# Prompt attention: the first softmax's reciprocal moves from a product over the map into the turn of the mixed weights

### What is the reference?

```python
s = jnp.einsum('bqhmd,bkhmd->bhmqk', qi, k).astype(F32) * scale
s = jnp.where(kpos[None, :] <= qpos[:, None], s, -jnp.inf)
pr = jax.nn.softmax(s, axis=-1)
att = pr[:, :, 0] - lam * pr[:, :, 1]
return jnp.einsum('bhqk,bkhe->bqhe', att.astype(v.dtype), v)
```

### What does the change do?

In `mix`, the product of map 0 by its reciprocal goes away. In its place VectorE makes a 128x128 diagonal matrix: the identity, each row scaled by the reciprocal of that query's first sum, in a new tile `scale` with two buffers. The coefficient of map 1 takes the first sum as a second factor, so that map 0 plus the coefficient times map 1 is the mixed map before its common factor. The turn of each block is then no transpose by the identity but a matrix product with the diagonal, which turns the block and scales its columns at once. The turn has a second wait, for the diagonal; the mix no longer waits for the scaling.

```diff
@@ attention
+        scale = st.sb("scale", [P, 2, P])
@@ turn(u), TensorE
+                    pe.wait_ge(scaled, u + 1)
                     pe.wait_ge(mixed, u + 1)
...
-                            last = pe.transpose(TB[r][:, (b - 4 * r) * P:(b - 4 * r + 1) * P], pr[0][u % 2][:, b * P:(b + 1) * P],
-                                                K.ident)
+                            last = pe.matmul(TB[r][:, (b - 4 * r) * P:(b - 4 * r + 1) * P], pr[0][u % 2][:, b * P:(b + 1) * P],
+                                             scale[:, u % 2], start=True, stop=True)
@@ mix(u), VectorE
                     dve.reciprocal(rl[:, b], l[:, b]).then_inc(recip, 1)
                     dve.wait_ge(recip, u + 1)
-                    dve.tensor_scalar(pr[0][b][:, :nk], pr[0][b][:, :nk], rl[:, b, 0:1], None, ALU.mult).then_inc(scaled, 1)
-                    dve.tensor_scalar(coef[:, b:b + 1], rl[:, b, 1:2], lam[:, 0:1], None, ALU.mult).then_inc(coefd, 1)
+                    dve.tensor_scalar(coef[:, b:b + 1], rl[:, b, 1:2], lam[:, 0:1], l[:, b, 0:1], ALU.mult, ALU.mult).then_inc(coefd, 1)
+                    dve.tensor_scalar(scale[:, b], K.ident, rl[:, b, 0:1], None, ALU.mult).then_inc(scaled, 1)
                     dve.wait_ge(coefd, u + 1)
-                    dve.wait_ge(scaled, u + 1)
                     dve.scalar_tensor_tensor(pr[0][b][:, :nk], pr[1][b][:, :nk], coef[:, b:b + 1], pr[0][b][:, :nk],
                                              ALU.mult, ALU.add).then_inc(mixed, 1)
```

### What does the profiler show before the change?

How to read it: one execution, slowest core, us unless ns; L and a number is a source line. 1 busy time by engine, 2 the same in 40 slices (tenths; PEclk the granted TensorE clock), 3 DMA queues, 4 the chain that set the end, 5 groups by cost and what they waited for, 6 DMA issues and landing times. The chain is left out here.

```text
span 3728.4 us, 65930 instructions
## 1 busy us (share of the span) xinstructions
PE 3406.7 (91%) x29166; PEld 2836.6 (76%) x29166; DVE 1154.4 (31%) x1968; ACT 908.2 (24%) x1542; POOL 460.2 (12%) x375
## 2 busy tenths in 40 slices
PE   5999687879999999979999699998899799999996
PEld 3667354559999999946555399998455799999995
DVE  1099653131111111151445333433232311112112
ACT  2001234122111111110245333332252311111111
POOL 0000110001122122100011111110000122122120
PEclk9999898889999999989999799999589899999998
DMA  2123342111111111112032322221300111111111
GB/s 79 51 49 96 123 159 92 34 34 40 46 49 48 37 54 46 35 35 87 31 135 104 124 45 55 51 46 50 122 0 1 46 41 51 42 52 49 37 46 61
DMA packets 171994, 222.35 MB, mean 60 GB/s; under 512 B 104739, under 2 KB 122916, under 8 KB 170692
## 3 DMA queue, kind: packets, MB, share of 16 engines
q1 hardware_dynamic: 159284, 174.42, 15.8%
q0 software_dynamic: 12432, 43.80, 3.3%
HBM read 180.63 MB, written 37.55 MB: 59 GB/s over the span
## 5 line engine op out<-in xcount | busy, mean ns | idle before, releaser
L2415 PE MATMUL f_out<-f_u_hi,f_weights_hi 128*128 128x352 f32 x2112 | 685.4, 325 | 48.0 <-DVE f_u_lo L2457 48.0
L2416 PE MATMUL f_out<-f_u_lo,f_weights_hi 128*128 128x352 f32 x2112 | 680.4, 322 | 0.0
L2417 PE MATMUL f_out<-f_u_hi,f_weights_lo 128*128 128x352 f32 x2112 | 679.9, 322 | 0.0
L2391 POOL TENSOR_TENSOR f_weights_lo<-f_weights,f_weights_hi 128x1024 fp32r<-128x1024 f32 (+2 forms) x168 | 323.1, 1924 | 1731.2 <-ACT f_weights_hi L2427 1731.2
L2415 PEld LDWEIGHTS f_out<-f_u_hi,f_weights_hi 128*128 128x128 f32 x2112 | 399.2, 189 | 50.2 <-issue 40.8
L1292 PE MATMUL rf_out<-rf_mixed,rf_weights 128*128 128x352 f32 (+2 forms) x1344 | 413.7, 467 | 24.0 <-DVE rf_mixed L1451 24.0
L2416 PEld LDWEIGHTS f_out<-f_u_lo,f_weights_hi 128*128 128x128 f32 x2112 | 399.7, 189 | 0.0
L2417 PEld LDWEIGHTS f_out<-f_u_hi,f_weights_lo 128*128 128x128 f32 x2112 | 398.7, 189 | 0.0
L1292 PEld LDWEIGHTS rf_out<-rf_mixed,rf_weights 128*128 128x128 f32 (+2 forms) x1344 | 246.9, 186 | 185.7 <-issue 49.6
L2415 PE MATMUL f_out<-f_inner_hi,f_weights_hi 128*128 128x352 f32 x1056 | 341.4, 323 | 4.0 <-DVE f_inner_lo L2488 4.0
L2480 DVE TENSOR_TENSOR f_product<-f_out,f_gate 128x352 f32<-128x352 f32 x132 | 69.3, 525 | 880.3 <-PE f_out L2417 880.3
(11 more groups left out here) (348 smaller groups left out, 4467.7 us busy)
## 6 DMA issues: line engine op xcount, KB each, us to landing
f_weights<-in_w_gu SPq DMA_DIRECT2D x88, 512.0 KB, 3.5
f_weights<-in_w_down SPq DMA_DIRECT2D x48, 256.0 KB, 2.6
rf_weights<-in_w_rkv SPq DMA_DIRECT2D x24, 512.0 KB, 3.6
f_weights<-in_w_down SPq DMA_DIRECT2D x32, 320.0 KB, 2.9
all_hT<-in_x SPq DMA_DIRECT2D x2, 4224.0 KB, 13.0
all_hT<-in_cache_k SPq DMA_DIRECT2D x32, 256.0 KB, 4.7
all_hT<-in_cache_k POOLq DMA_DIRECT2D x32, 256.0 KB, 4.3
all_hT<-in_cache_v SPq DMA_DIRECT2D x32, 256.0 KB, 3.6
```

Source lines behind the costliest of these rows:

```text
L2391: pool.tensor_tensor(lo[:, s, :w], raw[:, s, :w], hi[:, s, :w].bitcast(F32), ALU.subtract).then_inc(lo_ready, 1)
L2415: pe.matmul(out, hi[:, s, w], x_hi, start=(k == 0), stop=False)
L2416: pe.matmul(out, hi[:, s, w], x_lo, start=False, stop=False)
L2417: last = pe.matmul(out, lo[:, s, w], x_hi, start=False, stop=(k == parts - 1))
```

### How long did it take before?

| | us |
|---|---|
| median of 3 runs | 3728.64 (3728.14 to 3729.97) |
| the profiled execution, its own time | 3730.17 |
| its span, from the first to the last instruction | 3728.4 |
| TensorE busy in the span | 3406.7 |
| VectorE busy in the span | 1154.4 |
| ScalarE busy in the span | 908.2 |

### What happened to the run time?

New time over old: 1.0039, so close to no change.

| | before | changed |
|---|---|---|
| median of 7 runs, us | 3728.14 (3720.18 to 3729.97) | 3741.31 (3736.92 to 3744.37) |
| the profiled execution, its own time | 3730.17 | 3743.10 |
| its span | 3728.4 | 3741.5 |

The ratio is 1.0039, with an interval of 1.0027 to 1.0051: slower by 10 to 19 us. The medians lie 13.2 us apart, the two spans 13.1. The forecast was 3740.7, slower.

The account below looks back on a forecast made before the run. TensorE was taken to set the pace in prompt attention, VectorE having time to spare. Growth 12.3 plus slow turn 0.4 minus relief 0.6 gave 12.1 us, on 3728.64 making 3740.7; range 3735 to 3747, chance 0.83.

Parts of the forecast that it names:

- TensorE's growth, the main term: Prompt attention's turn on TensorE: a plain product takes two records a block, a transpose one; 12.3 us more on the path.
- The first half's growth: Blocks 0 to 3 of each turn: growth fully on the path, 3.07 us a head, 12.3 us for four heads.
- The second half hides: Blocks 4 to 7 of each turn: growth eats the values' wait for ScalarE's copy; without that cover it costs 4.5 us.
- the rival's 3745.2: Rival: all of the turn's growth shows, second halves costing their 4.5 us too, 16.6 us in all; chance 0.12.
- VectorE's relief: VectorE loses net 7.6 us of work; only three eight-block turns that wait for its mix start sooner, 0.6 us gained.
- The 0.4 us for one slow turn: One eight-block turn in attention runs at half clock, so its first half was to grow by 0.4 us more.
- the rival in which the clock pays the change back: Rival: denser turns keep attention's half-clock stretches at full clock, giving back 3.4 to 12 us; chance 0.12.

### Why was the prediction right?

**TensorE's growth, the main term.** Two records a block for one, at 0.111 us each, was right: 288 records, 2.05 us for eight blocks. Its size was a little low. The first half's growth was put at 0.13, 0.24, 0.35 and 0.47 us for one, two, three and more blocks. From turn to values, the profiles show 0.16, 0.27, 0.40 and 0.50, so 4 x (0.16 + 0.27 + 0.40 + 5 x 0.50) = 13.3 us against 12.3. The lengths of the values' groups had served as the measure, and the turn's groups are 0.03 us longer at the same count (0.49 for 0.46, 1.38 for 1.35).

**The second half hides.** Shown by the two halves run apart: no growth from turn to values at all with the second half plain, and the full 0.50 with the first. The range, 3735 to 3747, held the rival's 3745.2 as well, so the traces decide this and not the time. What the prediction missed is the one sample product at which 0.41 us of the second half shows.

**VectorE's relief.** 0.6 us was forecast, at three units. In the changed kernel these three turns start 0.13, 0.30 and 0.49 us sooner behind the unit ahead, 0.9 together. But not all of it is VectorE's. Ahead of the second and third, a sample product waits for VectorE behind a one-block turn, and that wait shrank by 0.16 us, as much as the one-block turn grew (from 0.76 to 0.59 and from 0.85 to 0.69). It shrank as much with VectorE as before and all blocks plain (0.60 and 0.69). So 0.3 us of the first halves' growth was swallowed there, and 0.6 is left for the mix. VectorE's mix itself became shorter than I had counted. For an eight-block unit, the time from the reciprocal to the end of the mix fell by 0.54 us and not by 0.47: 0.25 us had passed from the coefficient's start to the mix's, and now 0.19 pass from the coefficient to the diagonal and 0.19 on to the mix. The coefficient, for which I took nothing, costs 273 ns instead of 208, 2.1 us together, off the path.

**The half clock.** The 0.4 us for one slow turn did not come: that turn ran at full clock this time. A six-block and a seven-block turn fell into slow stretches instead (2.19 and 2.68 us). Four stretches in the stage, windowed as before:

```profile
419.10:422.50 3.40, 3.30 (x12) 1.67 (x16) 2.78 (x7) 0.00 (x0) 0.04 (x1) 0.50 0.85 259
470.30:473.70 3.40, 3.40 (x12) 1.50 (x16) 2.86 (x9) 0.00 (x0) 0.00 (x0) 0.50 0.80 247
538.60:545.40 6.80, 6.80 (x25) 3.38 (x26) 3.13 (x8) 0.00 (x0) 0.00 (x0) 0.50 0.07 28
586.30:593.20 6.90, 6.90 (x28) 3.90 (x29) 2.99 (x8) 0.00 (x0) 0.54 (x1) 0.51 0.11 41
sum 20.50, PE 20.40 PEld 10.45 DVE 11.76 ACT 0.00 POOL 0.57; mean PE 5.10 PEld 2.61 DVE 2.94 ACT 0.00 POOL 0.14
```

20.5 us at half clock against 24.0: the rival in which the clock pays the change back did not come about.

**What remains.** By the steps as measured, 13.3 - 0.6 - 0.3 + 0.4 = 12.8 us; the profiled execution has 12.0 by the end of attention, the difference being mostly half clock at other places. The 1.3 us that came up later lie in stages that the change does not touch, between the first and the last product of the feed-forward part shown above. That stretch took between 2800.7 and 2808.3 us in the eleven profiled executions, though no kernel changes it, so 1.3 us is within its spread. The clock does not explain it: in that stretch TensorE stood at half clock for 220.5 us before and for 214.9 after. Its cause stays open. That the median fell 0.6 us from the forecast is thus partly luck: the main term was 1 us too small, the 0.4 us of the slow turn did not come, the 0.41 at the sample product was not in the sum, and the seven runs alone spread over 7.5 us.

### What carries over to other kernels?

Before a scaling is folded into a transpose, count the records of both forms. Here an fp32 product by a diagonal cost two where the transpose cost one, on the engine that set the pace, to relieve one that was half idle. What such growth costs depends on what waits at the end of the group: the first half of a turn was naked, the second lay under a copy and was free but for one place. And a wait that every unit shows, like that for the copy, is a place for other work: moving one step into it brought more than either form of the turn could, though much of that gain came with fewer stretches of half clock, which was not foreseen.

### What did the runs show of the hardware that was not expected?

- A VectorE tensor_scalar on one column takes 273 ns with two column operands and 208 ns with one.
- An fp32r product by a 128x128 diagonal runs at the pace of a transpose, 1.11 us for eight blocks against 1.09; the plain fp32 one takes 2.05.
- After 25 us of idleness, 200 fp32 transposes brought the clock back to full just as 200 records of plain products did, 24.48 us against 24.90 in all.
- With one sample step moved behind the turn in the units of up to four blocks, the granted clock of the stage was 0.99 and, with the change, 1.00, where it had been 0.94.
